# A two-layer hybrid trunk in fp32: the order of its first loads, norm and splits rearranged

**Profiler page.** How to read it: one execution, slowest core, us unless ns; L and a number is a source line. 1 busy time by engine, 2 the same in 40 slices (tenths; PEclk the granted TensorE clock), 3 DMA queues, 4 the chain that set the end, 5 groups by cost and what they waited for, 6 DMA issues and landing times.

```text
span 1097.5 us, 15999 instructions
## 1 busy us (share of the span) xinstructions
PE 1064.5 (97%) x5740; PEld 915.2 (83%) x5740; DVE 838.0 (76%) x1178; ACT 649.4 (59%) x907; POOL 28.5 (3%) x76
## 2 busy tenths in 40 slices
PE   7999999999999999999999989999999999999997
PEld 6888788888999997898888877878888888888885
DVE  4889887664545546899888657898989898989895
ACT  4758554453434436558745456667767667676763
POOL 6000000120000000000000000000000000000000
PEclk9999999999999999999999989999999999999998
DMA  9625555755546455535455546989898989898981
GB/s 268 223 96 187 160 177 178 234 156 189 183 167 216 161 193 175 166 99 190 153 176 188 190 171 238 326 295 354 293 347 296 351 295 348 297 355 289 350 293 40
DMA packets 125325, 248.66 MB, mean 227 GB/s; under 512 B 4912, under 2 KB 50034, under 8 KB 125280
## 3 DMA queue, kind: packets, MB, share of 16 engines
q1 hardware_dynamic: 123136, 243.02, 64.9%
q0 software_dynamic: 2144, 5.03, 1.9%
HBM read 246.99 MB, written 1.05 MB: 226 GB/s over the span
## 4 chain that ended last, share of the span: by engine, by line
PE 86%; DVE 7%; ACT 4%; DMA 2%; issue 1%; ACTq 0%; SPq 0%; DVEq 0%
PE bank L348 26%; PE bank L350 25%; PE bank L349 25%; DVE wlo L336 4%; ACT whi L329 2%; DMA ring<-in_w_in 2%; PE bank L907 2%; PE bank L906 1%; PE bank L965 1%; PE bank L927 1%; DVE h L1367 1%; PE bank L928 1%; DVE x L1365 1%; PE bank L616 0%; PE bank L606 0%
## 5 line engine op out<-in xcount | busy, mean ns | idle before, releaser
L336 DVE TENSOR_TENSOR wlo<-ring,whi 128x1024 fp32r<-128x1024 f32 (+2 forms) x506 | 540.9, 1120 | 92.7 <-ACT whi L329 92.0
L348 PE MATMUL bank<-whi,hTh 128*128 128x512 f32 (+3 forms) x1328 | 477.5, 360 | 11.0 <-DVE wlo L336 9.0
L329 ACT CAST whi<-ring 128x1024 fp32r<-128x1024 f32 (+2 forms) x506 | 456.9, 971 | 26.3 <-PE bank L350 15.4
L350 PE MATMUL bank<-whi,hTl 128*128 128x512 f32 (+3 forms) x1328 | 467.6, 352 | 0.0
L349 PE MATMUL bank<-wlo,hTh 128*128 128x512 f32 (+3 forms) x1328 | 467.2, 352 | 0.0
L348 PEld LDWEIGHTS bank<-whi,hTh 128*128 128x128 f32 x1328 | 250.9, 189 | 51.6 <-DVE wlo L336 17.3
L350 PEld LDWEIGHTS bank<-whi,hTl 128*128 128x128 f32 x1328 | 250.7, 189 | 30.4
L349 PEld LDWEIGHTS bank<-wlo,hTh 128*128 128x128 f32 x1328 | 251.2, 189 | 28.1 <-issue 0.5
L348 PE MATMUL bank<-whi,oTh 128*128 128x512 f32 x216 | 85.9, 397 | 1.4 <-DVE oTl L1703 1.4
L349 PE MATMUL bank<-wlo,oTh 128*128 128x512 f32 x216 | 84.2, 390 | 0.0
L350 PE MATMUL bank<-whi,oTl 128*128 128x512 f32 x216 | 84.2, 390 | 0.0
(11 more groups left out here) (294 smaller groups left out, 779.9 us busy)
## 6 DMA issues: line engine op xcount, KB each, us to landing
ring<-in_w_in SPq DMA_DIRECT2D x40, 1024.0 KB, 5.1
ring<-in_moe_w_down SPq DMA_DIRECT2D x40, 1024.0 KB, 5.4
ring<-in_moe_w_gate SPq DMA_DIRECT2D x32, 1024.0 KB, 7.5
ring<-in_moe_w_up SPq DMA_DIRECT2D x32, 1024.0 KB, 7.6
ring<-in_moe_w_gate SPq DMA_DIRECT2D x16, 768.0 KB, 6.0
ring<-in_moe_w_up SPq DMA_DIRECT2D x16, 768.0 KB, 4.4
ring<-in_ffn_w_gate SPq DMA_DIRECT2D x11, 1024.0 KB, 5.3
ring<-in_ffn_w_up SPq DMA_DIRECT2D x11, 1024.0 KB, 5.6
```

The lines of the kernel that those rows point to most:

```text
L329: nc.scalar.copy(whi[pc.part(hf)][:, 0:n], pc.raw[:, hf * n:(hf + 1) * n]).then_inc(hi_done, 1)
L336: nc.vector.tensor_tensor(wlo[q][:, 0:n], pc.raw[:, hf * n:(hf + 1) * n], whi[q][:, 0:n].bitcast(F32), ALU.subtract).then_inc(lo_done, 1)
L348: nc.tensor.matmul(o, sh, wh, start=start, stop=False)
L350: return nc.tensor.matmul(o, sl, wh, start=False, stop=stop)
```

**Starting point.**

- time, median of 3 runs: 1096.45 us (1096.25 to 1100.16)
- profiled execution: its own time, its span: 1099.26 us, 1097.5 us
- PE busy: 1064.5 us (97%)
- VectorE busy: 838.0 us (76%)
- ScalarE busy: 649.4 us (59%)
- DMA mean rate: 227 GB/s
- first column matmul starts, piece 0 / piece 2: 17.75 us / 30.26 us

**Reference program.**

```python
def rmsnorm(x, g):
    xf = x.astype(jnp.float32)
    y = xf * lax.rsqrt(jnp.mean(xf * xf, axis=-1, keepdims=True) + NORM_EPS)
    return (y * g.astype(jnp.float32)).astype(x.dtype)

def conformer_conv(a, g, conv_w, conv_b, ln_g, ln_b):
    z = a * jax.nn.sigmoid(g)
    ...

def hybrid_mixer(h, pos, w_in, ...):
    proj = h @ w_in
    gates, pa, pb, pc, pd = jnp.split(proj, IN_SPLITS, axis=-1)
    ...
    y = sum(jax.nn.sigmoid(gates[..., n * D_MODEL:(n + 1) * D_MODEL]) * (o @ w_branch[n])
            for n, o in enumerate((o_a, o_b, o_c, o_d)))
    return y @ w_out

def reference(x, positions, attn_norm, ffn_norm, w_in, ...):
    for l in range(DEPTH):
        h = rmsnorm(x, attn_norm[l])
        x = x + hybrid_mixer(h, positions, w_in[l], ...)
        h = rmsnorm(x, ffn_norm[l])
        if l % 2 == 0:
            x = x + swiglu(h, ...)
        else:
            x = x + moe_swiglu(h, ...)
    return x
```

**Change tried.** The norm row of the first norm moves from GpSimd's queue to SyncE's, between the two halves of x, with a semaphore of its own. GpSimd waits until piece 0 has landed before it issues the 17 parameter loads, and until piece 9 has landed before it issues the next norm row. In the first norm the four blocks of h (two token tiles by two column halves) are made, transposed and split with the first column half of both token tiles ahead of the second half, and the split of piece 0 stands between the two column halves on ScalarE and VectorE. The warm-up products on TensorE go from 12 and 10 to 4 and 6. ScalarE makes a small copy first. In both layers the gate's product (`glu`) on VectorE stands ahead of the split of piece 4, and the parameter preparation (`prep`) moves from piece 2 to piece 3, behind the transposes of the gate's product.

```diff
+def h_order(k):
+    return [(m, g) for g in range(2) for m in range(MT)] if k == 0 else [(m, g) for m in range(MT) for g in range(2)]
+
+def h_count(k, m, g):
+    return 4 * k + h_order(k).index((m, g)) + 1
...
         @block.sync
-            for m in range(MT):
-                sp.dma_start(x[:, m, :], a['x'][0, P * m:P * (m + 1), :]).then_inc(x_in[m], 16)
+            sp.dma_start(x[:, 0, :], a['x'][0, 0:P, :]).then_inc(x_in[0], 16)
+            sp.dma_start(gain[:, :], a['attn_norm'][0:1, :].to_broadcast([P, D])).then_inc(gain0_in, 16)
+            sp.dma_start(x[:, 1, :], a['x'][0, P:2 * P, :]).then_inc(x_in[1], 16)
...
         @block.gpsimd
-            load_gain(0)
...
+            pool.wait_ge(raw_in[Piece(0).slot], Piece(0).landed)
             load_params(0)
...
+            pool.wait_ge(raw_in[Piece(9).slot], Piece(9).landed)
             load_gain(1)
...
         @block.tensor
-                for m in range(MT):
-                    for g in range(2):
-                        pe.wait_ge(h_ready, 4 * k + 2 * m + g + 1)
+                for m, g in h_order(k):
+                    pe.wait_ge(h_ready, h_count(k, m, g))
...
                 def small(s):
-                    if s == 2:
-                        prep(l)
                     if s == 3:
                         d_zT(l)
+                        prep(l)
...
-            idle_products(12)
+            idle_products(4)
             transposed_h(0)
-            idle_products(10)
+            idle_products(6)
...
         @block.scalar
-            def norm_upper(k, m):
-                for g in range(2):
-                    act_e.wait_ge(hT_mm, 4 * k + 2 * m + g + 1)
+            def norm_upper(k, part):
+                for m, g in h_order(k)[2 * part:2 * part + 2]:
+                    act_e.wait_ge(hT_mm, h_count(k, m, g))
...
                 if k == 0:
                     norm_upper(k, 0)
+                    split_hi(act_e, Piece(0), piece_half(0))
                     norm_upper(k, 1)
-                    split_hi(act_e, Piece(0), piece_half(0))
                     split_hi(act_e, Piece(1), piece_half(1))
                     link(square_sum(k, 0))
...
             act_e.wait_ge(const_ready, 1)
+            nc.scalar.copy(stat[:, 63:64], eps[:, :])
             token_norm(0)
...
         @block.vector
-            def lower_hT(k):
-                for g in range(2):
+            def lower_hT(k, groups=(0, 1)):
+                for g in groups:
                     for m in range(MT):
-                        dve.wait_ge(hT_hi, 4 * k + 2 * m + g + 1)
+                        dve.wait_ge(hT_hi, h_count(k, m, g))
...
+                if k == 0:
+                    dve.wait_ge(gain0_in, 16)
+                    for m, c in h_order(0):
                         dve.wait_ge(x_in[m], 16)
+                        cols = slice(512 * c, 512 * (c + 1))
+                        V.tensor_tensor(hm[:, m, cols], x[:, m, cols], gain[:, cols], ALU.mult).then_inc(h_ready, 1)
...
                 if k == 0:
+                    lower_hT(k, (0,))
                     split_lo(dve, Piece(0), piece_half(0))
+                    lower_hT(k, (1,))
                     split_lo(dve, Piece(1), piece_half(1))
...
                 for s in range(MIX_PIECES):
+                    if s == 2:
+                        glu(l)
                     if s == 9:
...
-                    if s == 2:
-                        glu(l)
+                    if s == 3:
                         prep(l)
```

More of the change, by code:

```diff
@@ L252, in build_trunk @@
         pool_seq, dve_seq, act_seq = sem("pool_seq"), sem("dve_seq"), sem("act_seq")
-        gain_in, gain_free = sem("gain_in"), sem("gain_free")
+        gain0_in, gain_in, gain_free = sem("gain0_in"), sem("gain_in"), sem("gain_free")
         param_in = sem("param_in")
@@ L454, in load_gain @@
             def load_gain(k):
-                if k:
-                    pool.wait_ge(gain_free, 2 * k)
+                pool.wait_ge(gain_free, 2 * k)
                 src = a['attn_norm' if k % 2 == 0 else 'ffn_norm'][k // 2:k // 2 + 1, :]
@@ L524, in transposed_h @@
             def transposed_h(k):
-                for m in range(MT):
-                    for g in range(2):
-                        pe.wait_ge(h_ready, 4 * k + 2 * m + g + 1)
[L529 to L532, removed]
+                for m, g in h_order(k):
+                    pe.wait_ge(h_ready, h_count(k, m, g))
+                    for j in range(4):
+                        last = nc.tensor.transpose(bank[h_bank(k, m, g)][:, P * j:P * (j + 1)],
+                                                   hm[:, m, P * (4 * g + j):P * (4 * g + j + 1)], ident[:, :])
+                    last.then_inc(hT_mm, 1)
             def prep(l):
@@ L1350, in token_norm @@
             def token_norm(k, last_piece=None, stage=0, piece=None):
-                dve.wait_ge(gain_in, 16 * (k + 1))
-                for m in range(MT):
-                    if k == 0:
+                if k == 0:
+                    dve.wait_ge(gain0_in, 16)
+                    for m, c in h_order(0):
                         dve.wait_ge(x_in[m], 16)
[L1357 to L1361, removed]
-                        cols = slice(512 * c, 512 * (c + 1))
-                        o = x[:, m, cols]
-                        if k:
+                        cols = slice(512 * c, 512 * (c + 1))
+                        V.tensor_tensor(hm[:, m, cols], x[:, m, cols], gain[:, cols], ALU.mult).then_inc(h_ready, 1)
+                else:
+                    dve.wait_ge(gain_in, 16 * k)
+                    for m in range(MT):
+                        if m == 0:
+                            dve.wait_ge(m0_done, stage)
+                        else:
+                            dve.wait_ge(w_used, 2 * last_piece.number + 2)
+                        for c in range(2):
+                            cols = slice(512 * c, 512 * (c + 1))
+                            o = x[:, m, cols]
                             V.tensor_tensor(o, o, bank[sum_bank(k, m, c)][:, :], ALU.add).then_inc(x_new, 1)
                             dve.wait_ge(x_new, 4 * (k - 1) + 2 * m + c + 1)
-                        V.tensor_tensor(hm[:, m, cols], o, gain[:, cols], ALU.mult).then_inc(h_ready, 1)
+                            V.tensor_tensor(hm[:, m, cols], o, gain[:, cols], ALU.mult).then_inc(h_ready, 1)
                 V.engine_nop().then_inc(gain_free, 2)
-                lower_hT(k)
                 if k == 0:
+                    lower_hT(k, (0,))
                     split_lo(dve, Piece(0), piece_half(0))
+                    lower_hT(k, (1,))
                     split_lo(dve, Piece(1), piece_half(1))
-                elif k < 3:
+                else:
+                    lower_hT(k)
+                if 0 < k < 3:
                     split_lo(dve, piece, piece_half(1) if k == 2 else HALF)
```

**Outcome.** New time over old: 0.9962, so close to no change.

The changed kernel took 1094.09 us (median of 19 runs, 1090.34 to 1096.76) and the kernel before 1098.22 us (19 runs, 1096.25 to 1102.82): a ratio of 0.9962, 95% interval 0.9950 to 0.9974, that is 4.1 us less (2.9 to 5.5). It is faster, but by less than 0.5%, and by less than the 6.2 us forecast. The profiled execution took 1093.06 us and spans 1091.3 us.

A forecast was written before the change was run, and what follows sets the result against it. Waiting for data was taken to bound the first 30 us, TensorE the rest. Piece 2 starting 6.2 us earlier, kept whole, with the mixers' reorderings at nothing, gave 1090.3 us, likely between 1088.5 and 1093.0 us.

The forecast's parts named there:

- the 6.2 us forecast: At the kernel's start, piece 2 would start at about 24.0 us, 6.2 us earlier, and that gain would reach the end.
- The main cause of the gain: At the start, small parameter rows cut the queues to 140 to 173 GB/s; parameters behind piece 0 land piece 1 earlier.
- The size at piece 2: At the start, piece 1 lands at about 13.7 us and piece 2 starts at about 24.0 us, 6.2 us earlier.
- what the start gains should reach the end whole: From 30 us on TensorE is busy 29.74 of 30.00 us, so all 6.2 us should last to the end.
- the reorderings in the mixers: Inside the two mixers, moving the gate's product and the parameter preparation should be worth nothing.
- The size of the whole: Whole kernel: 1090.3 us, likely 1088.5 to 1093.0 us; faster by over 0.5% 0.60, within 0.5% 0.37, slower 0.03.
- The strongest way to the other side: At the start, fewer warm-up passes could leave all 48 matmuls slow, 22 us instead of 11; time 1100 us.

**Why the prediction was wrong.**

**The main cause of the gain was named rightly.** The kernel became 4.1 us faster because the 17 parameter loads of GpSimd's queue no longer delay the weight pieces at the start, and because the norm row lands earlier (next paragraph). With only the wait that holds them back taken out of the changed kernel, piece 1 landed at 20.2 us again, TensorE started piece 2 at 30.55 us (before: 30.26 us), and the time was that of the kernel before (1098.41 against 1098.53 us, ratio 1.0006, 0.9989 to 1.0024). The Trainium skill, in "DMA: Bandwidth & Descriptors", section "Queues, rings and completion order", says that "each SDMA engine round-robins between the queue rows it has work for, at *packet* granularity"; the trace agrees in so far as, with both queues at work from 14 to 28 us, GpSimd's queue holds 54.4% of the engines' time for 1.46 MB and SyncE's 46.1% for 1.82 MB.

**The size at piece 2 was right, with a bound closer than forecast.** The forecast had piece 1 land at 13.7 us and TensorE start piece 2 at 24.0 us; piece 1 landed at 13.4 us, and TensorE started piece 2 at 24.14 us. Piece 1 was no longer waited for: ScalarE took it up at 13.54 us, straight from piece 0, which had landed at 10.68 us, and casts of hTh. TensorE was the other bound. The forecast had it through pieces 0 and 1 by 23.2 us, since the norm row no longer holds h; it started at 13.14 us, was through at 24.14 us and had no gap there. So the earlier norm row was about half of the gain and not slack: with the row back on GpSimd's queue, where it lands at 10.38 us, piece 2 is split 2.9 us later and starts on TensorE 2.9 us later. With the parameters held back and nothing else, piece 2 was split 2.8 us earlier than before, but TensorE reached it only 1.3 us earlier, and 1.35 us were left near 100 us. Fewer warm-up products gave 0.6 us at piece 2 and 0.8 us near 100 us.

**The step that failed: "what the start gains should reach the end whole".** Of 6.2 us at piece 2, 5.45 us were left at 94 us. The forecast had asked of the later parameters only whether they land ahead of their own preparation (they did), and had put what they do to later pieces at nothing. The parameters had not gone away, they had moved: in 14 to 28 us they ran against pieces 3 to 5, so piece 5's transfer ended at 32.6 us, 7.8 us after its release, and ScalarE waited for pieces 4 and 5, which it had not done before. From there the wait runs through ScalarE's and VectorE's small steps of the latent branch to the transposes of its queries, where TensorE, which had kept its 6.24 us until then, is held up and loses 0.6 us (bracket: idle before, and what ended it); 0.2 us more go by 91 us:

```profile
74.14 0.39 PE L358 MATMUL bank<-whi,hTl 128*128 128x512 f32 x1
74.83 1.08 PE L585 MATMUL bank<-ident,ctq 128*96 128x128 f32 x8 [0.30 <-DVEq L1490]
```

With 8 of the 17 loads left out the pieces were in time and the gain stayed at 6.23 us. The argument from a busy TensorE (29.74 of 30.00 us) held only for the order of arrivals before the change; when every engine came 6 us earlier, the next transfers became the bound.

**A second miss: the reorderings in the mixers were said to be worth nothing.** With the gate's product and the parameter preparation put back in their old places, the gain near 100 us was 4.97 instead of 5.45 us; TensorE's weight loads then waited 0.4 us for the last parameter, and TensorE 0.55 us for the gate's product. So they were worth about 0.5 us near 100 us (1.2 us at 38 us, ahead of the loss at 74 us). They were put back in both layers at once; the difference is there by 38 us, in the new start, and does not grow in the second layer.

**The size of the whole was off as well, and that is not settled in full.** The measured 1094.09 us lies 3.8 us above the forecast of 1090.3 us. The largest term is the sum's starting point, 1.8 us: it stood on a median of three runs of the kernel before, 1096.45 us, where 19 runs gave 1098.22 us. The rest, 2.0 us, is gain that did not come: some 0.8 us is the loss at 74 us, and the other 1.3 us or so lie between the gain of the traces, 5.4 us, and the measured one, 4.1 us (2.9 to 5.5); one trace of each kernel is at the upper end of that interval, and what makes up the difference stays open. Runs of either kernel scatter over 6 us, and go mostly with the granted clock: of the changed kernel's 19 runs the three at 0.997 took 1090.34 to 1092.41 us, the three at 0.991 to 0.993 1095.56 to 1096.41 us. That alone does not close the gap: a line through time against granted clock puts the changed kernel at 1093.6 us and 19 further runs of the kernel before at 1098.0 us, both at 0.995, still 4.4 us apart. The output's transfer varies too: 4.0 us in four of the eight traces, 5.0 to 5.4 us in the other four, the kernel before among the first and the changed kernel among the second. How often each happens in either kernel is not shown.

**The strongest way to the other side did not happen.** The fear was that with fewer warm-up products the 48 matmuls of pieces 0 and 1 run at the pace of the first warm-up passes. With 8 warm-up passes instead of 24 ahead of the transposes, they took as long as before (10.77 us from the first start to the last in both), and with the old warm-up put back 10.78 us. Its price was also set too high: the passes' own ratio, 0.203 to 0.120 us, makes 19 us of 11.2 us, and not 22 us.

**What to carry to other kernels.**

At a kernel's start, order the loads by who needs them first across all queues, not only within one: 1.5 MB of small parameter rows on another queue took away the whole gain of a better order on the first. A load that is put off still has to be carried, so look for the pieces that it will meet next; here it cost 0.8 of 6.2 us. When a wait is taken away, look at once for the next bound: with the parameters held back alone, TensorE's 11.0 us of work on pieces 0 and 1 swallowed more than half of the earlier split. A gain at the start is worth what is left of it a few stages later, which the starts of one repeated instruction in two traces show to a tenth of a microsecond where run times scatter by microseconds; read them on the engine that bounds, as VectorE showed 4.57 us at piece 4 while TensorE still had 6.24 us.

**What the runs showed of the hardware that was not expected.**

The granted TensorE clock fell to 1.2 GHz in the middle of both traces, 6.8 us at 648 us in one and 3.4 us at 222 us in the other, with TensorE busy 3.72 of 4.00 us in the latter's window; the loss was 3.0 and 1.5 us, in places that the change doesn't touch. The eight traces don't share one place: three have a fall of 6.8 us at 643 to 648 us, two one of 3.4 us at 222 to 223 us, one a fall of 3.4 us at 22 us, and two have none before the end. In the window just ahead of the fall at 222 us TensorE had been less busy than usual, as the windows of the changed kernel show (second value: PE busy); but the kernel before passes through the same stretch, 5.4 us later, as little busy and without a fall, so what brings a fall on is not shown:

```profile
218.00:222.00 4.00, 2.43 (x18) 1.63 (x15) 3.93 (x7) 2.61 (x6) 2.92 (x5) 1.00 0.73 203
```

```profile
223.40:227.40 4.00, 2.45 (x18) 1.65 (x16) 3.93 (x7) 2.61 (x6) 2.93 (x5) 1.00 0.81 227
```

The first line is the changed kernel's, the second that of the kernel before. With both queues at work in 14 to 28 us, GpSimd's small rows took 54.4% of the DMA engines' time for 1.46 MB and SyncE's pieces 46.1% for 1.82 MB: per MB about 1.5 times as much.
